# Expert lists requested in other pieces, turned by some columns, and six passes ahead

**Profile.** How to read it: one execution, slowest core, us unless ns; L and a number is a source line. 1 busy time by engine, 2 the same in 40 slices (tenths; PEclk the granted TensorE clock), 3 DMA queues, 4 the chain that set the end, 5 groups by cost and what they waited for, 6 DMA issues and landing times.

```text
span 1097.5 us, 13692 instructions
## 1 busy us (share of the span) xinstructions
PE 934.3 (85%) x4773; PEld 440.3 (40%) x4773; DVE 404.1 (37%) x975; ACT 202.2 (18%) x415; POOL 242.0 (22%) x301
## 2 busy tenths in 40 slices
PE   4979987997988889799899897899797979999784
PEld 3564555465534544333333332333232324333231
DVE  5957447857873652123111111111111111111116
ACT  6050031141213131111111110111110111111103
POOL 1910029002300166102111211112111210222012
PEclk9989998998999899899899998999898999999988
DMA  9720120231226118899999999999999999999945
GB/s 325 304 77 5 74 78 0 77 90 70 47 79 231 46 55 346 359 377 385 394 381 384 385 389 392 376 381 374 370 394 382 372 374 376 359 339 388 381 147 195
DMA packets 66421, 289.66 MB, mean 264 GB/s; under 512 B 17291, under 2 KB 18539, under 8 KB 41392
## 3 DMA queue, kind: packets, MB, share of 16 engines
q1 hardware_dynamic: 45376, 250.21, 57.7%
q0 software_dynamic: 13232, 35.04, 12.2%
q10 hardware_dynamic: 7744, 3.53, 1.2%
HBM read 257.14 MB, written 41.18 MB: 272 GB/s over the span
## 4 chain that ended last, share of the span: by engine, by line
PE 47%; issue 29%; DVE 13%; ACT 5%; DMA 4%; ACTq 1%; SPq 0%; POOL 0%; DVEq 0%; POOLq 0%
PE bank L998 24%; PE bank L1944 21%; DVE arena L1592 3%; DVE arena L698 2%; PE bank L1036 2%; DMA prm<-expert_lists 1%; DVE arena L800 1%; ACT arena L1265 1%; DMA sum_rows<-arena,xs 1%; ACT arena L1252 1%; DVE bb L720 1%; DMA qkv_samples<-arena 1%; DVE arena L1923 1%; DMA arena<-in_x_prompt 1%; DVE arena L1905 1%
## 5 line engine op out<-in xcount | busy, mean ns | idle before, releaser
L998 PE MATMUL bank<-arena 128*32 128x512 f32 (+6 forms) x2930 | 539.7, 601 | 82.2 <-issue 52.9
L998 PEld LDWEIGHTS bank<-arena 128*32 128x32 f32 (+3 forms) x2930 | 198.3, 132 | 391.1 <-issue 376.4
L1944 PE MATMUL bank<-arena 128*128 128x512 f32 (+9 forms) x1208 | 309.2, 444 | 32.7 <-ACT arena L1549 8.5
L1944 PEld LDWEIGHTS bank<-arena 128*128 128x128 f32 (+4 forms) x1208 | 173.0, 191 | 162.3 <-issue 128.8
L465 POOL DMA_INDIRECT arena<-h_rows,xs x42 | 43.6, 1039 | 466.7 <-DVE bb L720 455.3
L698 DVE SCALAR_TENSOR_TENSOR arena<-arena,xs,bank 128x256 f32<-128x256 f32 x42 | 27.7, 660 | 312.1 <-issue 271.5
L695 DVE COPY arena<-bank 128x512 f32<-128x512 f32 x41 | 28.4, 692 | 179.1 <-PE bank L998 174.6
L554 ACT ACTIVATE arena<-bank 128x256 f32<-128x256 f32 x42 | 16.1, 383 | 328.7 <-PE bank L998 284.2
L474 POOL DMA_INDIRECT sum_rows<-arena,xs x41 | 64.6, 1576 | 53.4 <-DVE arena L695 30.6
L1592 DVE TENSOR_TENSOR arena<-arena 64x512 f32<-64x512 f32 (+8 forms) x79 | 68.3, 865 | 6.5 <-DMA arena<-o_samples 3.8
L484 POOL DMA_INDIRECT expert_lists<-arena,ncim x40 | 39.8, 994 | 91.4 <-issue 87.7
(11 more groups left out here) (231 smaller groups left out, 529.1 us busy)
## 6 DMA issues: line engine op xcount, KB each, us to landing
arena<-in_w_gate_e SPq DMA_DIRECT2D x64, 1024.0 KB, 18.4
arena<-in_w_up_e SPq DMA_DIRECT2D x64, 1024.0 KB, 34.5
arena<-in_w_down_e SPq DMA_DIRECT2D x64, 1024.0 KB, 33.8
arena<-in_w_in SPq DMA_DIRECT2D x5, 2048.0 KB, 9.0
expert_lists<-arena SPq DMA_DIRECT2D x1, 8482.5 KB, 28.9
arena<-in_x_prompt SPq DMA_DIRECT2D x8, 512.0 KB, 5.9
arena<-in_w_out SPq DMA_DIRECT2D x2, 2048.0 KB, 8.3
arena<-sum_rows SPq DMA_DIRECT2D x8, 512.0 KB, 7.9
```

Source lines behind the costliest of these rows:

```text
L998: return nc.tensor.matmul(o, l, r, start=start, stop=stop, skip_group_check=True)
L1944: return nc.tensor.matmul(o, l, r, start=start, stop=stop, skip_group_check=True, **kw)
```

**Old kernel.**

| what | value |
|---|---|
| median of three (lowest, highest) | 1097.52 us (1096.21, 1099.22) |
| the profiled execution: its time, its span | 1099.3 us, 1097.5 us |
| mean granted TensorE clock | 0.946 |
| TensorE busy | 934.3 us (85%) |
| VectorE, ScalarE, GpSimd busy | 404.1, 202.2, 242.0 us |
| DMA packets, bytes | 66421, 289.66 MB |

**Reference program.**

```python
def moe(h, w_router, router_bias, w_gate_e, w_up_e, w_down_e, w_gate_sh, w_up_sh, w_down_sh):
    ...
    _, eidx = lax.top_k(jnp.where(emask, sel, -jnp.inf), TOP_K)
    w = jnp.take_along_axis(scores, eidx, axis=1)
    w = w / jnp.sum(w, axis=-1, keepdims=True) * ROUTED_SCALE
    gates = jnp.einsum('tk,tke->te', w, jax.nn.one_hot(eidx, N_EXPERTS, dtype=jnp.float32)).astype(h.dtype)
    hg = jnp.einsum('td,edf->tef', h, w_gate_e)
    hu = jnp.einsum('td,edf->tef', h, w_up_e)
    act = jax.nn.silu(hg) * hu * gates[..., None]
    routed = jnp.einsum('tef,efd->td', act, w_down_e)
    shared = (jax.nn.silu(h @ w_gate_sh) * (h @ w_up_sh)) @ w_down_sh
    return routed + shared
```

**Patch.**

```diff
+AHEAD = 6
...
+def segments(u):
+
+    parts = []
+    for r, c0, width, first in UNITS[u]:
+        if parts and parts[-1][0] == r and parts[-1][3] + parts[-1][2] == first:
+            parts[-1] = (r, parts[-1][1], parts[-1][2] + width, parts[-1][3])
+        else:
+            parts.append((r, c0, width, first))
+    return parts
+
+
+SEGMENTS_BEFORE = [sum(len(segments(w)) for w in range(u)) for u in range(NU)]
+
+
+def turned(u):
+
+    parts = []
+    for n, (r, c0, width, first) in enumerate(segments(u)):
+        k = 5 * (SEGMENTS_BEFORE[u] + n) % 16 if u >= LISTS else 0
+        parts.append((r, c0 + k, width - k, first))
+        if k:
+            parts.append((r, c0, k, first + width - k))
+    return parts
...
-    return 16 * sum(len(UNITS[w]) for w in range(u % LISTS, u + 1, LISTS))
+    return 16 * sum(len(turned(w)) for w in range(u % LISTS, u + 1, LISTS))
...
-            for r, c0, width, first in UNITS[u]:
-                e = act.value_load(order_i[0:1, r:r + 1], min_val=0, max_val=NE - 1)
+            e, known = None, None
+            for r, c0, width, first in turned(u):
+                if r != known:
+                    e, known = act.value_load(order_i[0:1, r:r + 1], min_val=0, max_val=NE - 1), r
                 act.dma_start(...)
...
-            if u + LISTS < NU:
-                act_list(act, u + LISTS)
+            if u + AHEAD < NU:
+                act_list(act, u + AHEAD)
...
             act_rows(act, 0)
+            for u in range(LISTS, AHEAD):
+                act_list(act, u)
             for u in range(NU):
...
+        for r_, c0, width, first in turned(u):
+            unit[c0:c0 + width, u] = first + np.arange(width)
         for r_, c0, width, first in tiles:
-            unit[c0:c0 + width, u] = first + np.arange(width)
             unit[c0:c0 + width, 64 + u] = TT * ACCS[u][r_] - FAR
```

**Effect.** The edit cost 2.0% of the run time.

The changed kernel took 1117.51 us (median of 4, 1114.15 to 1125.47) where the kernel before, on the same chip, took 1096.87 us: a ratio of 1.0198, 95% interval 1.0139 to 1.0257. It is 20.6 us slower, clear of the noise. The profiled execution's span is 1116.6 us, at a mean granted clock of 0.933 (before 0.946).

A forecast was written before the change was run, and what follows sets the result against it. The prediction took the weight stream on full DMA engines to bound most of the stage. The turn's 10 us, part returned where TensorE limits late, left 7.5 us of gain: 1090 us, range 1080 to 1099.

The forecast's parts named there:

- DMA engines were full and the weight stream set the pace: Routed passes: DMA engines full, mean share 1.01 to 1.02; weight stream sets the pace; TensorE busy 84.5 to 90.5 of 100 us.
- the new fetches cost 0.32 us each, off the path: ScalarE's queue: 27 more list fetches at 0.32 us each, 9 us of ScalarE time, off the path.
- the turn evens out the DMA engines, 10 us, of which 7.5 reach the end: Gathered and added rows: the turn spreads 10 us more on the fullest DMA engine; 7.5 us gained after TensorE's limit.
- merged pieces and the lead of six do little: List fetches: pieces and lead of six do little alone; a fetch lands in 5.7 us, a pass takes about 13 us.
- The way to the other side: Full DMA queues: turn balances nothing, smaller, more numerous fetches delay weights 0.1 to 0.2 us each, 4 us; slower 0.13.

**Why the prediction was wrong.**

I forecast 1090 us, faster, and the kernel became 20.6 us slower.

**The main cause.** Turning a list by k columns cuts it into pieces of odd lengths, and by the count of completion writes a fetch of an awkward number of rows uses few DMA engines, one for 53, 59, 61, 83 or 89 rows. Beside the full weight stream these rows started one at a time, 0.32 us apart or more, and a fetch behind them stood in ScalarE's queue, up to 15.0 us. SiLU waits behind it and TensorE behind SiLU: its idle time before the gated transposes rose from 12.3 to 67.2 us, and 57.8 us of that come right behind stalled fetches. With the turn kept and the pieces cut into multiples of 16 rows and rests under 16, the kernel took 1096.6 us; with the turn left out, 1098.0; with the same odd pieces and no turn, 1143.0.

**That DMA engines were full and the weight stream set the pace: right.** The share of 1.01 to 1.02 stood, and TensorE's waits for weights before (eight of them, 35.0 us, end with a landing of weights) show it from the other side. While ScalarE stood still the weights caught up, so 38.9 us of the 54.9 us came back as shorter waits of the products. Some pass times, from one scatter's issue to the next (passes counted from 0), show loss and return:

```
pass       before   changed
 4 to  5    14.0      23.1
 8 to  9    13.1      22.9
17 to 18    13.6      21.4
28 to 29    13.0      21.8
16 to 17    16.5      11.9
21 to 22    21.6      12.7
39 to 40    17.2      10.1
```

**That the new fetches cost 0.32 us each, off the path: the step that failed.** 27 more at 0.32 us were to be 9 us of ScalarE's spare time. I took the duration of fetches of 32, 64 and 128 rows for that of 83 and 13. The issues took 106.6 us more (148.4 for 41.8); 16 fetches alone stood 96.2 us. I also read ScalarE's busy share, 12 to 13.5 in 100, as room; what counts is room in its order, and in the kernel before the time between a pass's last fetch and the next SiLU is 4.6 us (median, 2.0 at least). The number of fetches by itself didn't matter: 200 of them, none with over 8 rows to an engine, cost nothing.

**That the turn evens out the DMA engines, 10 us, of which 7.5 reach the end: not borne out.** It rested on an assumption, that rows are dealt to the engines by column modulo 16, which no run shows. With wide fetches the turned kernel is about 1 us faster than the unturned, and the intervals of the two (0.9966 to 0.9989, 0.9977 to 1.0001) overlap. With the odd pieces the turned kernel is some 25 us faster than the unturned (1117.5 and 1143.0), so where the columns lie does matter to a crowded engine; how, stays open.

**That merged pieces and the lead of six do little: right by themselves,** 1098.0 us beside 1098.6 of before. With the odd pieces the lead does matter: with four passes it took 1144.5 us, as VectorE stood waiting for late lists as well.

**The way to the other side was the wrong one.** I gave 1101.5 us for more and smaller fetches that delay weights. The up weights landed 16.9 us after their issue (median), before 34.5: they weren't delayed; the queue of the engine that asked was.

**What to carry to other kernels.**

Beside a full DMA stream, keep the number of rows (partitions) of a DMA of small rows a multiple of 16, or below 16; where a region must be begun in the middle, cut it at multiples of 16 and take the rest by itself, since here 63 more fetches cost nothing and the narrow ones 20 us. An engine that issues DMAs and also computes on the path stands still when its DMA queue does, so look at the longest issue in its queue, not the median. When waits move from weights to an engine, the loss can be less than the stalls' sum, here 20.6 us for 96.2. Price a row of a narrow DMA by the busiest stretch: here 0.32 us beside the weights, 0.44 us on average with gathered rows as well.

**What the runs showed of the hardware.**

**Rows decide how many DMA engines a fetch uses.** In all eight traces the packets of q10, less the sum over the fetches of the largest divisor up to 16 of the rows, are 5984 (7744 - 1760 before, 7068 - 1084 in the changed kernel and three others, 7168 - 1184, 8176 - 2192 and 7244 - 1260). The Trainium skill, page "DMA: Bandwidth & Descriptors", section "Why a DMA increments its semaphore by 16 and not by 1", gives this rule, the largest number up to 16 that divides the slowest dimension of both sides; the traces agree. The same section says that the lowest-numbered engines are taken; no run here shows which.

**A narrow queue goes a row at a time beside the weight stream.** In the stall of 15.0 us the 260-byte rows started at

```
us: 862.39 862.71 863.03 863.35 863.68 864.00 864.32 864.64
```

0.32 us apart, where an 8 KB packet of the weight queue took 0.309 us (median). That fits one weight packet for each row: about three rows a us, and 61 rows need 20 us (an estimate). Other rows start about 0.64 us apart, which fits a gathered row's turn besides (a 4 KB packet of q0 took 0.327 us, median). The same page, section "Queues, rings and completion order", says that an engine takes its queues in turn, packet by packet; the spacing agrees. It gives 9 to 17 descriptors as typical for a packet; here one row went per turn, and the measurement decides.

**A held fetch goes on when about 70 rows are left, but not always.** With one fetch of 31 rows and one of 1 row in each pass, 22 of 26 stalls ended when 65 to 72 rows of the fetches ahead had not yet started; in the changed kernel, 8 of 16 at 70 to 76, and the other eight at 96 to 179, where fetches over several engines are among those ahead. The number alone doesn't tell which fetch is held: in the changed kernel some passed in under 0.5 us with 86 to 126 rows ahead not yet started. What decides stays open. No single fetch has to be long: 31 rows behind each other in pass after pass of 13 us did not drain.
